# Two instead of three plain tile pairs at the head of each feed-forward, the input sums moved forward, the stores of pairs one tile later

## The edit

PF becomes 2, so 20 pairs go by block products. On ScalarE and VectorE the work of the plain stretch is put in a new order: the sums of the input for k = 0 come ahead of the first gate taps, those for k = 1 to 3 ahead of the first value taps; the hidden sums of the first pair of tiles leave the plain stretch and fall into block step 0. Since the steps are counted from tile 2 and no longer from tile 3, the stores of pairs are issued at odd step numbers, one tile later.

```diff
-PF = 3
+PF = 2
...
                     up_load(L, t0, i)
-                    if i % 2 == 0:
+                    if i % 2 == 1:
                         pair_out(L, i // 2)
...  ScalarE
-            for f in range(2):
+            def gate_half(f):
                 evac(f, 0)
                 taps(f, 0)
+
+            def gate_silu(f):
                 for s in range(2):
                     silu(f, s)
-                evac(f, 1)
-                taps(f, 1)
-                for k in range(f, 2 * f + 1):
-                    t3_hi(k)
+
+            gate_half(0)
+            gate_silu(0)
+            evac(0, 1)
+            taps(0, 1)
+            for k in range(3):
+                t3_hi(k)
             for k in range(4):
-                (t2: wait, round_piece)
+                t2_hi(k)
             t3_hi(3)
-            evac(2, 0)
-            taps(2, 0)
+            gate_half(PF - 1)
             act.wait_ge(w_used, t0 + PLAIN - 1)
             for n in range(2):
                 up_block(n)
-            evac(2, 1)
+            gate_silu(PF - 1)
+            evac(PF - 1, 1)
+            up_block(2)
             for k in range(4):
-                (t1: wait, round_piece)
-            for n in range(2, 4):
-                up_block(n)
-            for s in range(2):
-                silu(2, s)
-            taps(2, 1)
+                t1_hi(k)
+            up_block(3)
+            taps(PF - 1, 1)
             for k in range(4):
-                (t4: waits, round_piece)
+                t4_hi(k)
...  VectorE
-            for f in range(2):
-                both(f, 0)
-                if f == 1:
-                    sums(1)
-                both(f, 1)
-                for s in range(2):
-                    prod(f, s)
-                if f == 1:
-                    hidden_sums(0, range(4))
-                sums(2 * f)
-                t3_lo(f)
+            sums(0)
+            both(0, 0)
+            for k in range(1, 3):
+                sums(k)
             dve.wait_ge(w_used, t0 + 2)
             sums(3)
-            t3_lo(2)
+            both(0, 1)
+            for k in range(3):
+                t3_lo(k)
             for k in range(4):
                 t2_lo(k)
             t3_lo(3)
-            both(2, 0)
+            for s in range(2):
+                prod(0, s)
+            both(PF - 1, 0)
             for k in range(4):
                 t1_lo(k)
-            both(2, 1)
+            both(PF - 1, 1)
             for k in range(4):
                 t4_lo(k)
```

More of the change, by code:

```diff
@@ L1200, in square, with t2_hi, t1_hi, t4_hi @@
                 act_square(act, next_norm, pos, s, hT[:, k, :], sq)
-            for f in range(2):
+            def t2_hi(k):
+                act.wait_ge(sem("t_sum"), t_base(L) + 4 * k + 3)
+                round_piece(k, 3, rpieces[place(k, 5)][:, :])
+            def t1_hi(k):
+                act.wait_ge(sem("t_sum"), t_base(L) + 4 * k + 1)
+                round_piece(k, 4, ahi[:, k, halves[1]])
+            def t4_hi(k):
+                act.wait_ge(sem("t_lo"), t_count(L, "t1", k))
+                act.wait_ge(sem("t_sum"), t_base(L) + 4 * k + 4)
+                round_piece(k, 2, rpieces[place(k, 4)][:, :])
+            def gate_half(f):
                 evac(f, 0)
                 taps(f, 0)
+            def gate_silu(f):
                 for s in range(2):
                     silu(f, s)
-                evac(f, 1)
-                taps(f, 1)
-                for k in range(f, 2 * f + 1):
-                    t3_hi(k)
+            gate_half(0)
[4 more added lines that the diff above has]
+                t3_hi(k)
             for k in range(4):
-                act.wait_ge(sem("t_sum"), t_base(L) + 4 * k + 3)
-                round_piece(k, 3, rpieces[place(k, 5)][:, :])
+                t2_hi(k)
             t3_hi(3)
-            evac(2, 0)
-            taps(2, 0)
+            gate_half(PF - 1)
             act.wait_ge(w_used, t0 + PLAIN - 1)
@@ L1219, in act_mlp @@
                 up_block(n)
-            evac(2, 1)
+            gate_silu(PF - 1)
+            evac(PF - 1, 1)
+            up_block(2)
             for k in range(4):
-                act.wait_ge(sem("t_sum"), t_base(L) + 4 * k + 1)
-                round_piece(k, 4, ahi[:, k, halves[1]])
-            for n in range(2, 4):
-                up_block(n)
-            for s in range(2):
-                silu(2, s)
-            taps(2, 1)
+                t1_hi(k)
+            up_block(3)
+            taps(PF - 1, 1)
             for k in range(4):
-                act.wait_ge(sem("t_lo"), t_count(L, "t1", k))
-                act.wait_ge(sem("t_sum"), t_base(L) + 4 * k + 4)
-                round_piece(k, 2, rpieces[place(k, 4)][:, :])
+                t4_hi(k)
             for i in range(SF):
```

## The program it belongs to

```python
def causal_dwconv(x, w, b):          # k = 3 taps over positions
    ...
def conv_ffn(h, w_up, conv_w, conv_b, w_down):   # w_up 1024 x 5632, w_down 2816 x 1024
    u = causal_dwconv(h @ w_up, conv_w, conv_b)
    g, val = jnp.split(u, 2, axis=-1)
    return (jax.nn.silu(g) * val) @ w_down
...
h = h + conv_ffn(rms_norm(h, f_norm_g[layer]), f_w_up[layer], ...)
```

## The kernel as it stood

| | |
|---|---|
| time, median of 3 runs | 2260.4 us (2259.27 to 2263.41) |
| profiled execution's own time | 2255.15 us |
| span of its profile | 2253.4 us |
| granted TensorE clock, mean | 0.994 |
| busy: TensorE / weight loads / VectorE / ScalarE / GpSimd | 98% / 80% / 63% / 43% / 50% |
| idle of TensorE before block products (L949), both feed-forwards | 4.5 us (named: `upv` L1105) and 5.0 us (named: issue) |
| DMA, mean | 90 GB/s |

### One profiled run, no edit

How to read it: one execution, slowest core, us unless ns; L and a number is a source line. 1 busy time by engine, 2 the same in 40 slices (tenths; PEclk the granted TensorE clock), 3 DMA queues, 4 the chain that set the end, 5 groups by cost and what they waited for, 6 DMA issues and landing times. The chain is left out here.

```text
span 2253.4 us, 29138 instructions
## 1 busy us (share of the span) xinstructions
PE 2200.1 (98%) x10189; PEld 1802.5 (80%) x10189; DVE 1430.1 (63%) x2100; ACT 971.1 (43%) x1735; POOL 1137.4 (50%) x767
## 2 busy tenths in 40 slices
PE   9999999999999999999999999999999999999998
PEld 7786777888788888888888878878778888888886
DVE  6956565248866666787651115673797666669855
ACT  5535555224544544544431114451454544444443
POOL 2314334333677777655634332214257777765542
PEclk9999999999999999999999999999999999999999
DMA  5100000312123232674321110003023232248332
GB/s 184 47 19 1 1 0 29 122 38 80 71 89 122 89 122 89 207 250 114 98 103 56 47 47 29 26 34 119 19 89 122 89 116 95 104 153 296 102 98 94
DMA packets 66593, 203.36 MB, mean 90 GB/s; under 512 B 7392, under 2 KB 7520, under 8 KB 63392
## 3 DMA queue, kind: packets, MB, share of 16 engines
q1 hardware_dynamic: 63584, 187.19, 24.3%
q10 hardware_dynamic: 2880, 14.49, 1.7%
HBM read 152.89 MB, written 48.76 MB: 89 GB/s over the span
## 5 line engine op out<-in xcount | busy, mean ns | idle before, releaser
L596 POOL TENSOR_TENSOR whi<-stage,cons 128x1024 fp32r<-128x1024 f32 x60 | 117.9, 1964 | 540.9 <-PE ps L884 336.3
L882 PE MATMUL ps<-ahi,whi 128*128 128x512 f32 x896 | 368.0, 411 | 5.9 <-DVE alo L854 1.8
L884 PE MATMUL ps<-ahi,wlo 128*128 128x512 f32 x896 | 350.1, 391 | 0.0
L883 PE MATMUL ps<-alo,whi 128*128 128x512 f32 x896 | 349.8, 390 | 0.0
L674 POOL TENSOR_TENSOR wlo<-stage,whi 128x512 fp32r<-128x512 f32 x152 | 205.1, 1360 | 143.4 <-ACT whi L1135 143.4
L674 POOL TENSOR_TENSOR wlo<-A,whi 128x512 fp32r<-128x512 f32 x132 | 187.3, 1423 | 167.1 <-ACT whi L1147 167.1
L949 PE MATMUL ps<-ahi,whi 128*128 128x512 f32 x608 | 237.3, 390 | 4.5 <-ACT upv L1105 4.5
L1001 PE MATMUL ps<-x_hi,whi 128*128 128x512 f32 x616 | 240.7, 391 | 0.0
L1005 PE MATMUL ps<-x_hi,wlo 128*128 128x512 f32 x616 | 239.7, 389 | 0.0
L1003 PE MATMUL ps<-x_lo,whi 128*128 128x512 f32 x616 | 239.7, 389 | 0.0
L951 PE MATMUL ps<-alo,whi 128*128 128x512 f32 x608 | 237.2, 390 | 0.0
(11 more groups left out here) (338 smaller groups left out, 4657.0 us busy)
## 6 DMA issues: line engine op xcount, KB each, us to landing
stage<-in_wt SPq DMA_DIRECT2D x140, 512.0 KB, 4.1
hops<-hs SPq DMA_DIRECT2D x20, 1792.0 KB, 6.6
x_late<-hops SPq DMA_DIRECT2D x122, 256.0 KB, 2.7
A<-in_wt SPq DMA_DIRECT2D x88, 256.0 KB, 6.4
x_early<-hops SPq DMA_DIRECT2D x32, 256.0 KB, 5.1
hT<-in_xt SPq DMA_DIRECT2D x16, 256.0 KB, 6.6
hT<-in_xt ACTq DMA_DIRECT2D x8, 512.0 KB, 7.9
spill<-hT ACTq DMA_DIRECT2D x1, 4096.0 KB, 12.7
```

The costliest lines, as they stand in the source:

```text
L596: nc.gpsimd.tensor_tensor(whi[:, slot, :], stage[:, st, :], one_col.to_broadcast([P, 1024]), ALU.mult).then_inc(w_hi, 1)
L882: nc.tensor.matmul(bank, hi, rhs_k[0][:, tok], start=k_first, stop=False)
L883: nc.tensor.matmul(bank, hi, rhs_k[1][:, tok], start=False, stop=False)
L884: return nc.tensor.matmul(bank, lo, rhs_k[0][:, tok], start=False, stop=k_last)
```

## Expected

VectorE, making the block products' operands at the head of each feed-forward, ends last. T4's 4.5 us plus a stall of 2 to 4 us give 7 to 8 us per layer, about 15 us: 2275 us, range 2264 to 2284.

## On the chip

New time over old: 1.0101, so slower.

The changed kernel takes 2279.2 us (median; 2277.03 to 2285.2) against 2259.8 us for the kernel before in the same comparison: a ratio of 1.0101, 95% interval 1.0084 to 1.0118. It is slower by 19 us as the two medians have it and by about 23 us as the ratio has it, which isn't their plain quotient (1.0086). The executions of the kernel before that were measured with the experiments had medians of 2257.6 us (19 of them) and 2255.7 us (7), nearer to the ratio. The profiled execution of the changed kernel took 2277.03 us, with a span of 2274.9 us against 2253.4 us, 21.5 us more.

A forecast was written before the change was run, and what follows sets the result against it.

The forecast's parts named there:

- The saving of TensorE: Head of each feed-forward: a plain pair's 96 matmuls become 84, giving back 2.7 us per layer, 5.4 us in all.
- T4 is late by 4.5 us per layer: First block step: VectorE delivers T4 at about 571.5 us; with one more 19.0 us step, 4.5 us later per layer.
- A new stall of 2 to 4 us per layer: Block step 0: next tile's gate taps wait for the first pair's store, costing 2 to 4 us per layer.
- The 2.69 us that VectorE waits for ScalarE's roundings: Before T4: some waits for ScalarE's roundings after the last plain evacuation, counted within 571.5 us, no separate size.
- The way to the other side: Plain stretch: VectorE's sums run undelayed, T4 starts near 565 us, the store hides; about 2256 us; faster given 0.08.

## Afterwards

### Why the prediction was right, and which of its terms were off

The forecast was slower, 2275 us, because one plain pair less leaves VectorE too little time for the operands of the block products. Measured were 2279.2 us against 2259.8 us (ratio 1.0101, 1.0084 to 1.0118). The forecast loss was 15 us; the medians give 19, the profiles 21.5 and the ratio 23 us. The main cause is the forecast one. With a single tap operation per half tile taken off VectorE for the two plain tiles (5.8 us per layer, the rest of the changed kernel as it was) the time fell by 20 us to 2259.7 us, and the product with T4 (the last sum of the input that the first block step needs) started 11.3 us earlier. Of these, 5.0 us came from VectorE's rests (the low parts of the sums), which were no longer lengthened beside GpSimd. So the run shows that VectorE's work sets this product, but not that 5.8 us of taps alone are worth 20 us.

*The saving of TensorE, 2.7 us per layer.* The count is right (24 matmuls fewer in both layers) and worth nothing here, since TensorE waits. With products repeated so that TensorE had 8.2 us more to do in each layer, T4 didn't start later.

*T4 is late by 4.5 us per layer.* The mechanism was right, the size too small. T4 was put at 571.5 us on the scale of the kernel before, 76.6 us after the norm's first spreading product; it came at 78.9 us. One block step of 19.0 us has now to follow it that used to lie ahead of it, and it had come at 91.0 us. That makes 78.9 + 19.0 - 91.0 = 6.9 us in the first layer and 6.6 in the second, 13.5 us of the 23 us by which the two stretches grew. What was mis-sized is the work of VectorE beside GpSimd: the eight rests for T3 and T2 took 8.16 us, where they had taken 5.1 us in the kernel before, and 4.92 us once three GpSimd operations beside them were cut to 8 columns, with T4 3.2 us earlier. All sixteen rests took 18.9 us, against 16.4 before; T4 came 2.3 us later than forecast. The longer rests fall on this very stretch, because GpSimd's first weight blocks became due just when VectorE makes them: the three operations stand from 541.4 to 546.6 us, the eight rests from 540.8 to 549.0 us. The run with the shorter GpSimd operations still took 2278.2 us, since part of its gain went into a longer wait in the next step and more time at half clock. The 2.69 us that VectorE waits for ScalarE's roundings were foreseen; with ScalarE's SiLUs put behind them T4 came 3.1 us earlier, but the kernel took 2279.2 us as before, since GpSimd's blocks then ran beside the rests as well and T2 waited 4.20 us.

*A new stall of 2 to 4 us per layer from the first pair's store in step 0.* Right in place: the gate taps of tile 2 waited 2.79 us for the DMA and TensorE 2.15 us in step 1 (0.84 us in the second layer). Without that store the kernel took 2272.65 us, 6.6 us less, and T4 of step 0 didn't move. The stall itself is inside the range in the first layer and below it in the second; without the store the two stretches were 4.0 and 2.6 us shorter, the slow matmuls behind the stall included.

*What the sum left out: the clock.* In the changed kernel the granted clock is 0.51 to 0.52 from 553.3 to 560.2 us, from 570.4 to 573.9 and from 590.9 to 594.3, the lower of the two levels (1.2 of 2.4 GHz); each time TensorE was in a wait or had just ended one, of 5.22, 3.91 and 2.15 us. The matmuls of the first stretch stand ahead of T4, which waits anyway; those of the other two cost 1.7 us each (0.43 for 0.227 us from start to start). From T4 of step 0 to the down projection the first layer took 372.8 us, 19.0 of them for the added step, and 348.2 us before: it lost 5.6 us, of which 2.15 are the wait and the rest is the clock; the second lost 4.1 us with 0.84 of wait. Together that is about 6.7 us that the prediction had no term for. The sum then closes: 13.5 for T4, 3.0 for the stall and 6.7 for the clock are 23.2 us, and the two stretches grew by 23.1. The split is worked out from the two profiles; no run took the slow matmuls away alone.

*The way to the other side.* It said that with two splits of weight tiles gone VectorE's sums would run undelayed. They didn't: the first of them now stand beside the split of the last plain tile, 2.27 and 2.78 us for operations that take 0.69 alone, and all sixteen sums together took 17.7 us, against 19.2 before. And the new order is no help by itself: with three plain pairs kept and only VectorE's sums moved forward the kernel took 2260.3 us, 1.0020 (1.0011 to 1.0030) of the one before, four hidden sums having gone from 2.87 to 6.85 us. Two plain pairs in the old order were not run, so what the new order is worth there stays open.

### What to carry to other kernels

A plain first part that looks like extra work can be the cover under which other engines make the operands of the cheaper scheme. Before it is shortened, lay the other engines' work for the first cheap product end to end: here T4 had to start more than 19.0 us earlier to pay, and VectorE let it start 12.2 us earlier. And count VectorE's operations with what GpSimd does at that moment, since moving work into a gap can move it beside GpSimd, where an operation on two operands in the on-chip memory was up to four times as long.

### What the runs showed of the hardware

An operation of VectorE with two operands in the on-chip memory, 128x512, takes 0.69 us alone and took up to 2.8 us beside an operation of GpSimd. The taps and mixes that take one operand from the accumulation banks kept 0.75 and 0.68 us in the same rows, beside GpSimd too. With GpSimd's three operations cut to 8 columns the eight rests fell from 8.16 to 4.92 us, which shows the cause. But it isn't always VectorE that takes longer: with one tap operation less the eight rests took 4.90 us, and the GpSimd subtraction beside them 3.83 us, where the one after it took 1.30. So a shift of a few microseconds can move the loss from one engine to the other. The Trainium skill, page "SBUF — State Buffer", section "Who interferes with whom", says the same: a VectorE instruction with two inputs there contends with a GpSimd instruction that reads it, and one with at most one such input, outside the modes that use both ports, does not; the lengths above agree.

Half clock came after short waits too. In the changed kernel waits of 5.22, 3.91 and 2.15 us were followed by it in the first layer, while the 3.32 us wait before the product with T4 in the first layer of the kernel before was not (no matmul behind it is at half clock). With the waits before T3 filled by repeated products, 2.24 us before T4 were still followed by it. So the length of one wait doesn't tell it, and filling some of the waits gave no time back. The granted clock also differs between executions of the same kernel: those of the kernel before that were measured with the experiments lie between 2252.0 us at a mean granted clock of 0.995 and 2260.5 us at 0.990. So a difference of 2 or 3 us between two profiled executions says little here.
